# Four matmuls on constants ahead of each batch's sums, and new tables of steps, in a streaming-encoder block on eight cores

## The chip, the cores and the metric

The kernel runs on the eight cores of one Trainium2 chip. Each core computes one batch element of eight, with the same program and without talking to the others. The time is device microseconds of the slowest core.

## The reference

For each batch element (4096 tokens, width 1024, one layer) the reference computes:

```python
h = rmsnorm(x, norm_g)
q, k, v, z_a, u_b, v_b, z_b, g_a, g_b = split(h @ w_in)       # 1024 -> 5632
# stick-breaking attention, 8 heads of 64, causal (before = s_idx < t_idx)
z = q @ k.T * 64 ** -0.5
log_keep = where(before, log_sigmoid(-z), 0)
log_stick = reverse_cumsum(log_keep) - log_keep
w = where(before, exp(log_sigmoid(z) + log_stick), 0)
y_a = (w @ v) * silu(z_a)
# spatial gating, chunks of 128 tokens, 8 groups of 64
y_b = gelu(u_b) * (w_spatial @ layernorm(gelu(v_b)) + b_spatial) * silu(z_b)
merged = sigmoid(g_a) * (y_a @ w_up_a) + sigmoid(g_b) * (y_b @ w_up_b)
out = rmsnorm(x + merged @ w_out, final_norm_g)
```

## The kernel before, in words

Three kinds of work run beside each other on every core. The **fills** are all the dense matmuls: phase A transposes the normalised input and projects it to q, k, v and z_a (L680 to L717, 8 matmuls of 128x512 to a group), phase B does the spatial gating, the merge gates, the up and output projections (L731 to L777). The fills use three PSUM banks `ps` in turn; a fill step is half of an 8-matmul group or a whole smaller one. They are the 1065 steps "f" of TensorE's table.

The **attention** works on units of 128 keys by 512 queries for a pair of heads, 576 in all. For each unit TensorE computes scores into one of two PSUM slots `lp` (`pe_z`, L810 and, on the diagonal, L816 for the mask); ScalarE turns them to sigmoids of the negative score in a ring of 28 slots in SBUF (`act_sig`, L1040); VectorE multiplies each with its predecessor (L1390), which gives running products of the "keep" shares over a segment of 4 to 16 units. Of each segment's last product ScalarE takes the logarithm (`act_ln`, L1050), and TensorE sums these logarithms over keys and over earlier segments by matmuls with constant triangular matrices (`pe_c`, L826, 128x512 each, into an `lp` slot): these are the **sums**. ScalarE's Exp of a sum (`act_x`, L1056) gives the factor X, with which VectorE scales the segment's ring slots, four at a time (L1398). The **outputs** (`pe_o`, L844) multiply the scaled slots by the differences of v. VectorE then applies the gate (L1413).

Segments are handled in 43 **batches**, with 76 segments and so 76 sums in all. The list `ENT` sets the order of scores and sums on TensorE: up to eight score units of the next batch, then all the sums of the batch before, then the rest of the scores. There are 652 such steps, "a" in TensorE's table; the outputs are 144 steps, "o".

What interleaves the three kinds is a table for each queue, written out as text: `PE_ORDER`, `ACT_ORDER`, `DVE_ORDER` and `SP_ORDER` (SyncE's queue of loads and stores: "f" for the fills' weights and inputs, "q", "z", "d" and "y" for the attention's). Each letter takes the next step of its own stream, so a table can shift one stream against another but can't change the order within one. Every engine works through its table in order and waits with semaphores at each step. GpSimd has no table: it follows the fills (powers of -0.5, output stores). `BY_VECTOR` lists the PSUM banks that VectorE empties in place of ScalarE.

A step of sums first waits until its `lp` slot has been read (`pe_slot`, two steps back in `ENT`) and then for the logarithm. The constants (identity, triangular and mask matrices) lie in the SBUF tile `cstb` from early on; its columns 512 to 1024 hold parts of them. TensorE's units of work are named in the profile by the line of the matmul: L697 and L700 for phase A, L731 v, L737 u and z, L744 the merge gates, L767 the up projections, L777 the output projection.

Of the kernel before, what the change touches and what calls it, by code (L numbers as in the profile page):

```python
# [34 lines left out]
PE_ORDER = unpacked(
    "43f2a2f3a3fa22f2a5f2a10f2a2f2a4f2a10f2a4f2a4f2a4f2a8fafa4faoa2f2a2fo2f2a2fo2a3fo2a3f2a2f2a4f2a4f2a5f"
    "3ao2aoa2o10f2a2f2a4fafa3f2a2f2a3f2a7f2a3fa2fa2f2o2afo2a3fo2f2a5f2a3f2a2f2a7f2a2f2a5f3o2a3f2a3f2a3f2a"
    "4fafa6f2a4f2afo4f2aof2a3fo2a2f2a3f2a7f2a2f2a4f2o2a3f2a3fo2a3f2a3f2a3f2a5f2a2f2a4f2o2a3fo2a3f2a3f2a2f"
    "2a2f2a3f2a6f2a3f2afo2f2ao2fo2a3fo2a3f2a2f2a2f2a5f2a9f2a2f2a4f2o2ao2ao8a3f2a3fafa2f2a4f2o2a3f2o2a3f2a"
    "3f2a2f2a2f2a6f2a2f2afo2fo2a3f2o2a3f2a2f2a4f2a3f2a5fo2a3f2o2a2f2a6f2a6f2a2fao3f2a3fo4a3f2a3f4a2o2afo"  # L40
    "2a2f2a3f2a3fa2f2a5f2o2a3f2a3f2a3f2a6f2a2f2ao3fo2a3fo2a2f2a2f2a3f3a2f2o2a3f2a3f2a3f2a7f2a2f2aoafa4f2o"
    "2a2f2a6f2a7f2a2faof2a3fo2a3f2af4a4f2af2a4fo2a3f2o2a3f2a2f2a2f2a4f3a3f2o2a3fo2a3f2a3f2a3f2a4f4ao2fo2a"
    "fo2a3f2a4f2a2f2a5fa2f2afaofa3f2o2a3f2a4f2a7f2a2f2a2f2a2of2a3fo2a2f2a2f3a3fa3faf2a5f2o2aof2a3f2a3f2a"
    "3f2a6f2af2ao2f2a3f2o2a3f2a2f2a2f2a4faf2a3fo2a4f2o2a3f2a4f2a2f4a2f2a3f2a4f2o2a3fo3a4fa4f3a3fafa2fa4f"
    "3ao2f2afo2a2fo2ao3afa2f2a4f4aofo2a3fo2a3f2a3f2a3f2a2f2a3f3af2o2a3f2o2a3f2a3f2a3f2a2f2a4f2a3f2a5fo2a"
    "3f2o2a2f2a6f2a3f2a6f2a5f2a2fao3fo2afo2aoafa2f2af4a5f2a2f2a5f2o2a3fo2a3f2a3f2a2f2a2f2a3f2a5fa2f2a3f2o"
    "2a3f2o2a3f2a2f3afa2f2a3f2a6f2a2f2a2foaoa3fo2a3fo2a3f2a6f2a4f2a3f2a2f2a2fao3fo2afo2ao7afa3f2a3f2a2f2a"
    "4f2o2a3f2o2a3f2a3f2a2f2a2f2a3f2a5faf2a3f2o2a3fo2afo2a3f2a2f2a3f2a3f2a6fafa2f2a2o2a2f2a3f2o2a4f2a3f2a"
    "5f2a3f2a4fa2f2ao2f2a2fo2aoao8afa5fa2fa2f2aoao2a3fa2o3f2a6fa6f4o32f")
ACT_ORDER = unpacked(  # L50
    "2re2re2r3er2er6erer3ae2aea4er3ere2a2e2aere2are2ae2a3e2aere2aere2a2eae3aer5araeae5ae2are2ae2a2er2a2e"
    "9ara3e2ae2aer2ae6aereae3a2e6aer2ae2re3aerae2ae2ar6aeaere3a2e3ar2a2rea2e4aer2aeaer9aereae3ae2ar2e2ae"
    "2a2e4ae4ae4ae6a2e4ae2ae2ae2ae4ae4aeaea2e2ar2ear2e3a3r2are2ra2eae3rear2e3a2e2are3reae19aeae3a2e4a2e4a"
    "e6aere4a2e8ar3ar2ar3a2era2era3era2e2r2aea2e2ra2eae2r2ar2a2er2arare5a3er6ae2ae5aeae2ae2ae2ae6aere2ae"
    "2ae4ae4ae6ar3ar3ar2a2e3a2r2eaere2a2e2ra2e2rea2e2rerae2aeaer2a2r2a3earae2ae10ae2ar2ae2ae6a2e2ae2ae3ar"
    "ae2ae6ae7ar3ar3ar2a2ear2a3e2re2a2e2r2a4ra2ereraer4ae2a2e2r2ae2a3er3arae7aeae4a2e4aear5a2e4a2e4ae2ae"
    "7arar3ar3a2e6ar2e2ara2rae2a3ra3e2ra2eae3r2aer2e2area2eaer3aer12ae6ae4a2e4aear3ae4ae4a2e4a2e8ar3ar2ar"
    "3a2era2era2r2ae3ra2e2rea2e3re3aea2e2rae4a3ear2ae3ar8aeae2ae2ae2ae2ae4arar3a2e2ae2ae8ar6ar2ara2e2ara"
    "2e2ae2r2e2a2e2ra2e2rea2e3r4ar2er3aea2erer2ae2ae16aeae3aer4a2e4ae2ae4a2e2ar4ar6ar2ar5ara2e4ar2ae2ra2e"
    "ra2r2e2a3e2ra2eae3r2area2e2aea2e2r2ar2are19a3e2aea2e2ae2a5e4r")  # L60
DVE_ORDER = unpacked(
    "6re3re4rer3e2re2r7e2r2e2re2pepep3e2r2erer2p2ep2e6r2e2pe2repe2p2epe2rpeprerp2epep3erx2eryx2erxyexrepy"
    "pepy3p2r3pe2rp2e2p3xyrx2eryp5epepr2er2pepepe2prpex2e2xey2rxerepyrper2per2prepe2per2erp2exe2xr2py2pe"
    "2pe2re2p2rerepep2erx2erx3exrperepy3pe4p2rp2exrx2erexpe2pe2pype2p2epepe2p2exex2ex4py2pepepepe2pepepep"
    "3exexe2xpr3pryr3pe3r2pe3r2pe7rpe9rperp6r2e2r2xr2x3rpy2rp2rp2rprp4e3rprpe2pepr2pxpx2e2xpr2py2p2epr3pe"
    "per2pep2er2x2e2xr2py2p2eperpeprpepererexexexr2p2r2p2erprp3rp7rprxe3rxe3rprprpy3rp4rerprp3rp3rp3rp3r"
    "2xexrp2rp2rpr3p2er2erp2rp2exrx2eprpy4p2er2p3eprxexexr3pepepr3p2er2x2eprpy2pepepe2re2pererprx2r2e2xp"
    "3r2p4rp3r2p4re3rpe9rp4rx2erx2rpre2ryp2rp2rp2rp2r2pr2p4e3rprpx2e2xr2epepr5pepeprpe2xexpr3peypeperpepe"
    "pr2p2er3x2epr3pepeprepre2pe2rep2rx2e2xrp3ryp4rpre2rep8rper2prp3rp4rprp3r2xerx2rp3re2rp2re2rp2rprp4e"
    "3r2prpe2per3x2epry5p2epr2pep2eprxexexr5p2epr3p2er2epre2xexeper2pyrerpeprprpr2pr3p2eprxe2re2x4rp3rpre"  # L70
    "p4re2rprprp3rp4rpe2rp3rp4rerp3rerp4rxrx2e2xepe2ry2rpepepr5pepeprpxp2x5p2epr2p3epr3p2er4x4pyp2eprpep"
    "2erpeprpe2pererexexexr2p2r2p2e2r3pe3rpe4rp3rpre6rerp8rp4rxer3x2rp3rey2rp2rp2rpe2rpr2p4e3rprpepexrpx"
    "2expr5pepepr3pepeprepep2eprxexe2xprepypep2e2r2pe4peprepre2peperx2rx2e2x2rprp2r2p4rp3rpre6reper2prp3r"
    "p4rerp4rp2rp2rxer3x2rp2ry2rp2rpr2pepr3e2rpr2pepeprpxpx2e2xper3p2epr5peper3pepepre2x2e2xpr3epyrp2epr"
    "2pe2pe2per2perpreprepxrx2r2e2xe2p3r2prp3rp3rprep3rpe3rprp4rp4rpe2rp7rx2erxe2x2rpy2rp2rp2rpr2pepr3e2r"
    "2pr2pxp3x11p4xy2er3er2er2er2er2er2erer3e2r2ere3r2e2r")
# [1500 lines left out]
```

## Time and profile before

| | |
|---|---|
| time, median of 3 runs | 1624.25 us (1541.71, 1636.65, 1624.25) |
| the profiled execution's own time | 1547.02 us |
| its span on the slowest core (core 4) | 1542.6 us |
| spans of the eight cores | 1512.8 to 1542.6 us |
| TensorE busy | 1347.5 us, 7409 matmuls |
| VectorE, ScalarE, GpSimd busy | 1196.8, 1141.2, 144.7 us |
| moved by DMA | 227.79 MB |

The profile shows one execution on its slowest core. A matmul's own duration overlaps that of the next; what a stream of them costs is the group's busy time divided by its count. PEld is the weight load beside the matmul. The granted clock is the share of the full TensorE clock. A wait is put down to the engine and line that ended it.

### The profile page before, as it was taken

Reading aid. Unit: us, or ns where it says so; the run is one execution under the profiler, and the core shown is the slowest. Engines: PE = TensorE matmul, PEld = TensorE weight load, DVE = VectorE, ACT = ScalarE, POOL = GpSimd, SP = SyncE. Lnnn points to the kernel's source line nnn. Section 1 sums busy time; section 2 is a strip of 40 time slices with the busy share of each in tenths; the row PEclk is TensorE's granted clock in tenths of the full one; section 3 lists DMA queues with packets and bytes.
Section 4 is the critical chain, followed back from the end, with each engine's and each line's share of the span. In section 5 each row is a group of like instructions: output and inputs, shape, how many; then the busy total and the mean of one; then the engine's idle time right before and its main releaser. Section 6 shows DMA issues by size and latency. Waiting matters only on the chain.

```text
span 1542.6 us, 26810 instructions; the slowest of 8 cores (1512.8 to 1542.6 us)
## 1 busy us (share of the span) xinstructions
PE 1347.5 (87%) x7409; PEld 566.1 (37%) x7543; DVE 1196.8 (78%) x1677; ACT 1141.2 (74%) x1420; POOL 144.7 (9%) x153
## 2 busy tenths in 40 slices
...
GB/s 221 159 164 176 170 142 122 152 188 127 111 187 85 170 187 124 104 165 179 131 112 199 147 102 155 175 118 99 152 177 135 114 197 141 109 162 157 151 143 96
DMA packets 95103, 227.79 MB, mean 148 GB/s; under 512 B 24816, under 2 KB 56048, under 8 KB 87792
## 3 DMA queue, kind: packets, MB, share of 16 engines
...
## 4 chain that ended last, share of the span: by engine, by line
PE 55%; issue 11%; ACT 11%; DVE 10%; DMA 10%; SPq 1%; POOL 1%; DVEq 0%; ACTq 0%; POOLq 0%
PE ps L744 11%; PE lp L810 7%; PE ps L844 7%; PE ps L697 6%; PE ps L767 5%; PE ps L777 5%; ACT ring L1040 4%; DMA U<-x 4%; DVE ring L1398 4%; PE ps L737 3%; PE lp L826 3%; PE ps L731 3%; PE ps L700 2%; DMA U<-w 2%; ACT L L1050 2%
## 5 line engine op out<-in xcount | busy, mean ns | idle before, releaser
L1040 ACT ACTIVATE ring<-lp 128x1024 f16<-128x1024 f32 x576 | 565.2, 1028 | 183.5 <-PE lp L810 135.4
L1390 DVE TENSOR_TENSOR ring<-ring 128x1024 f16<-128x1024 f16 x500 | 342.3, 687 | 100.4 <-ACT ring L1040 88.6
L1398 DVE TENSOR_TENSOR ring<-ring,X 128x4096 f16<-128x4096 f16 x144 | 325.4, 2285 | 49.5 <-ACT X L1056 49.4
L810 PE MATMUL lp<-q,kT 64*128 64x512 bf16 x1152 | 214.6, 416 | 52.1 <-ACT ring L1040 41.0
L744 PE MATMUL ps<-U 128*128 128x512 bf16 x993 | 244.5, 387 | 14.1 <-DVE U L1130 4.4
L697 PE MATMUL ps<-U 128*128 128x512 bf16 x739 | 179.6, 390 | 13.0 <-DVE U L1236 3.7
L844 PE MATMUL ps<-ring,dvb 128*64 128x512 f16 x1152 | 153.2, 398 | 27.9 <-DVE ring L1398 27.2
L744 PEld LDWEIGHTS ps<-U 128*128 128x128 bf16 x1024 | 94.6, 99 | 147.4 <-issue 51.9
L767 PE MATMUL ps<-U 128*128 128x512 bf16 x486 | 124.2, 393 | 17.6 <-DVE U L1313 6.2
L810 PEld LDWEIGHTS lp<-q,kT 64*128 64x128 bf16 x1152 | 68.3, 138 | 188.9 <-issue 186.4
L777 PE MATMUL ps<-U 128*128 128x512 bf16 x498 | 117.7, 383 | 5.0 <-DMA U<-w_s 3.5
L737 PE MATMUL ps<-U 128*128 128x512 bf16 x496 | 114.8, 379 | 2.3 <-issue 1.0
L697 PEld LDWEIGHTS ps<-U 128*128 128x128 bf16 x768 | 72.4, 100 | 107.9 <-issue 35.6
L1474 POOL TENSOR_TENSOR st<-st,nh 128x1 f32<-128x1 f32 x32 | 24.2, 755 | 814.4 <-DVE st L1371 814.2
L844 PEld LDWEIGHTS ps<-ring,dvb 128*64 128x64 f16 x1152 | 59.9, 112 | 109.1 <-issue 77.1
L1056 ACT ACTIVATE X<-lp 128x1024 f16<-128x1024 f32 x76 | 75.7, 1018 | 26.7 <-PE lp L826 26.7
L1283 DVE TENSOR_TENSOR U<-ps,U 128x512 f16<-128x512 f32 x116 | 77.4, 685 | 19.4 <-PE ps L767 18.4
L826 PE MATMUL lp<-L,cstb 128*128 128x512 f16 x272 | 75.9, 402 | 18.2 <-ACT L L1050 17.9
L1050 ACT ACTIVATE L<-ring,tiny 128x1024 f16<-128x1024 f16 x76 | 84.5, 1143 | 2.5 <-DVE ring L1390 2.0
L767 PEld LDWEIGHTS ps<-U 128*128 128x128 bf16 x512 | 47.7, 100 | 82.7 <-issue 35.6
L777 PEld LDWEIGHTS ps<-U 128*128 128x128 bf16 x512 | 47.8, 98 | 69.5 <-issue 17.5
L737 PEld LDWEIGHTS ps<-U 128*128 128x128 bf16 x512 | 47.5, 98 | 63.1 <-issue 10.2
...
## 6 DMA issues: line engine op xcount, KB each, us to landing
...
```

The costliest lines, as they stand in the source:

```text
L697: ins = e.matmul(ps, lhsT=W1[:, c, col:col + 128], rhs=hT1[t % 2][:, c, :], start=(c == 0), stop=(c == 7))
L737: ins = e.matmul(ps, lhsT=w[:, c, m * 128:(m + 1) * 128], rhs=hT3[:, c, :], start=(c == 0), stop=(c == 7))
L744: ins = e.matmul(ps, lhsT=w[:, o + c * 128:o + (c + 1) * 128], rhs=hT3[:, c, :], start=(c == 0), stop=(c == 7))
L767: ins = e.matmul(ps, lhsT=w[:, o + c * 128:o + (c + 1) * 128], rhs=(ya3 if kind == "pa" else gs3)[:, c, :], start=(c == 0), stop=(c == 3))
L777: ins = e.matmul(ps, lhsT=mT3[:, c, b * 128:(b + 1) * 128], rhs=w[:, c, :], start=(c == 0), stop=(c == 7))
L810: ins = e.matmul(ps[:, hh * 512:(hh + 1) * 512], lhsT=kT[HP[hh], p, base + i:base + 128 * G:G], rhs=qb[ch % 4][HP[hh], :], start=True, sto ...
L826: ins = e.matmul(ps[:, hh * 512:(hh + 1) * 512], lhsT=nLater if j == s else nOnes, rhs=Lb[j % 3][:, hh * 512:(hh + 1) * 512], start=(j == ...
L844: ins = e.matmul(OB[HP[hh], :], lhsT=dvb[b % 2][:, r0 + i, hh * 64:(hh + 1) * 64], rhs=ring[:, slot(k), hh * 512:(hh + 1) * 512], start=fi ...
L1040: e.activation(out=ring[:, slot(k), :], in_=ZP[TICK["z", k] % 2], func=AF.Sigmoid, scale=-0.125).then_inc(a_sig, 1)
L1050: e.activation(out=Lb[s % 3], in_=ring[:, slot(kl), :], func=AF.Ln, bias=tiny).then_inc(a_ln, 1)
L1390: e.tensor_tensor(out=ring[:, slot(k), :], in0=ring[:, slot(k - 1), :], in1=ring[:, slot(k), :], op=ALU.mult).then_inc(v_pr, 1)
L1398: e.tensor_tensor(out=ring[:, k:k + 4, :], in0=ring[:, k:k + 4, :], in1=Xb[s % 4].unsqueeze(1).to_broadcast([128, 4, 1024]), op=ALU.mult). ...
```

## The change

In front of the first sum of each batch, in the `lp` slot that the sum will use, TensorE runs four matmuls of 128x512 with the identity on columns 512 to 1024 of the constants. Each starts a new accumulation, and the sum's first matmul overwrites what they leave; nothing reads it. The four tables of steps are replaced. They hold as many steps of each letter as before; `ENT`, the batches and `BY_VECTOR` are the same. Of the tables the beginnings stand here, and the code whole.

```diff
 PE_ORDER = unpacked(
-    "43f2a2f3a3fa22f2a5f2a10f2a2f2a4f2a10f2a4f2a4f2a4f2a8fafa4faoa2f2a2fo2f2a2fo2a3fo2a3f2a2f2a4f2a4f2a5f"
-    "3ao2aoa2o10f2a2f2a4fafa3f2a2f2a3f2a7f2a3fa2fa2f2o2afo2a3fo2f2a5f2a3f2a2f2a7f2a2f2a5f3o2a3f2a3f2a3f2a"
...
+    "43f2a2f4a4f2a24f2a12f2a2f4a14f2a4f2a4f2a4f2a7f2a3fafoa2f2ao4faoa2f2a3fo2a3f2a4f2a4f2a4f2a5f3aoao2a2o"
+    "10f2a2f2a4f2a4f2a2f2a3f2a7f2a3fafa2f2o2a2fo2a3fof2a3f2a5f2afafa6f2a2f2a4f2of2a3fo2a3f2a2f2a3f2a8f2a"
...
 ACT_ORDER = unpacked(
-    "2re2re2r3er2er6erer3ae2aea4er3ere2a2e2aere2are2ae2a3e2aere2aere2a2eae3aer5araeae5ae2are2ae2a2er2a2e"
...
+    "2re2re2rer4er5er2er4ae2ae2a5er2er3e2a2er4aere2a3e2aere2aere2a2eae3ae5ar2aerae6aeraeae2a2er2a2e9ara3e"
...
 DVE_ORDER = unpacked(
-    "6re3re4rer3e2re2r7e2r2e2re2pepep3e2r2erer2p2ep2e6r2e2pe2repe2p2epe2rpeprerp2epep3erx2eryx2erxyexrepy"
...
+    "6re3re5r4e2re2r6e2r3e2re3pepe2p3e2r2erer2ep4e5rpre2pe2repepepe2rpeprerp2epepex3eyxerxy2erxryepre2pyp"
...
 SP_ORDER = unpacked(
-    "29fq4d3fq5fq6fq3f4d4fq4fy6fyfzfyz2f4dqy2zq3fyf2d2fzyfz6fq4fy2fz3f2dyq2fz10f2dyqz13fqf2dfy2fz3fqf2dyf"
...
+    "29f4d2q8fq3fq6f4d3fq5fy3fzy3fyz2f4dqzy2fzq3fyf2d2fzyfz3fq7fy5fz2dyq2fz10f2dqyz10fq3f2dyfz6f2dqyfz8f"
...
@@ -820,6 +820,9 @@
     def pe_c(e, s):
         first = SBS[s][6]
         ps = pe_slot(e, TICK["c", s])
+        if s == SB_OF[SBS[s][4]][0]:
+            for j in range(4):
+                e.matmul(ps[:, 0:512], lhsT=ident, rhs=cstb[:, 512:1024], start=True, stop=True)
         for j in range(first, s + 1):
             e.wait_ge(a_ln, j + 1)
             for hh in range(2):
```

## Rows read from the trace of the kernel before

**Rows 1.** The list of cores: span, mean granted clock.

```profile
core 4: 1542.6 us, clock 0.959
...
die 0 (median of its cores): 1522.5 us, clock 0.968
die 1 (median of its cores): 1524.3 us, clock 0.967
```

**Rows 2.** The page, busy times of the engines and chain that ended last.

```profile
PE 1347.5 (87%) x7409; PEld 566.1 (37%) x7543; DVE 1196.8 (78%) x1677; ACT 1141.2 (74%) x1420; POOL 144.7 (9%) x153
...
PE 55%; issue 11%; ACT 11%; DVE 10%; DMA 10%; SPq 1%; POOL 1%; DVEq 0%; ACTq 0%; POOLq 0%
```

**Rows 3.** Waits: engine line waited for, us in total, times, longest us.

```profile
ACT ring L1040 <- PE lp L810: 135.4, 109, 4.4
...
PE lp L810 <- ACT ring L1040: 41.0, 49, 7.8
...
PE ps L844 <- DVE ring L1398: 27.2, 25, 2.1
ACT X L1056 <- PE lp L826: 26.7, 29, 3.1
...
PE lp L826 <- ACT L L1050: 17.9, 16, 2.7
```

**Rows 4.** Busy time by stretch, between the sums of batches 7, 12, 33, 42.

```profile
core 4: us, PE busy (x) PEld busy (x) DVE busy (x) ACT busy (x) POOL busy (x), PEclk, DMA share, GB/s
415.00:571.50 156.50, 147.78 (x823) 61.61 (x836) 139.40 (x194) 129.77 (x165) 11.64 (x10) 0.97 0.45 155
571.50:1180.90 609.40, 536.05 (x2884) 217.50 (x2935) 509.74 (x737) 487.22 (x602) 51.58 (x42) 0.96 0.41 142
1180.90:1486.90 306.00, 275.53 (x1481) 113.49 (x1507) 266.84 (x373) 243.21 (x299) 26.50 (x20) 0.96 0.42 143
```

**Rows 5.** Timeline, first matmul of the sums of batches 7, 12, 33, 42.

```profile
415.10 1.24 PE L826 MATMUL lp<-L,cstb 128*128 128x512 f16 x5
...
571.54 1.03 PE L826 MATMUL lp<-L,cstb 128*128 128x512 f16 x4
...
1180.87 1.49 PE L826 MATMUL lp<-L,cstb 128*128 128x512 f16 x3
...
1486.92 1.24 PE L826 MATMUL lp<-L,cstb 128*128 128x512 f16 x5
```

**Rows 6.** Groups by line, mean ns of one and idle time before.

```profile
L744 PE MATMUL ps<-U 128*128 128x512 bf16 x993 | 244.5, 387 | 14.1 <-DVE U L1130 4.4 <-issue 2.5 <-DVE ring L1398 1.8
...
L777 PE MATMUL ps<-U 128*128 128x512 bf16 x498 | 117.7, 383 | 5.0 <-DMA U<-w_s 3.5 <-DVE U L1366 0.5 <-issue 0.5
L737 PE MATMUL ps<-U 128*128 128x512 bf16 x496 | 114.8, 379 | 2.3 <-issue 1.0 <-ACT U L911 0.8
...
L826 PE MATMUL lp<-L,cstb 128*128 128x512 f16 x272 | 75.9, 402 | 18.2 <-ACT L L1050 17.9
...
L737 PEld LDWEIGHTS ps<-U 128*128 128x128 bf16 x512 | 47.5, 98 | 63.1 <-issue 10.2
```

**Rows 7.** Timeline around the sums of two batches, [idle before <-releaser].

```profile
597.11 2.19 ACT L1050 ACTIVATE L<-ring,tiny 128x1024 f16<-128x1024 f16 x2
...
598.40 1.63 PE L826 MATMUL lp<-L,cstb 128*128 128x512 f16 x6 [1.49 <-ACT L L1050]
...
603.02 1.05 PE L844 MATMUL ps<-ring,dvb 128*64 128x512 f16 x8 [1.23 <-DVE ring L1398]
...
1323.88 1.63 PE L826 MATMUL lp<-L,cstb 128*128 128x512 f16 x6
```

**Rows 8.** Four stretches at the lower clock, by the columns of rows 4.

```profile
604.30:611.10 6.80, 5.76 (x23) 1.81 (x24) 6.80 (x10) 4.07 (x5) 0.00 (x0) 0.50 0.12 24
...
sum 23.80, PE 19.82 PEld 6.52 DVE 23.44 ACT 11.99 POOL 0.00; mean PE 4.95 PEld 1.63 DVE 5.86 ACT 3.00 POOL 0.00
```

**Rows 9.** Waits of SyncE's own queue.

```profile
SPq L603 <- PE ps L767: 323.1, 56, 12.4
```

More of the change, by code:

```diff
@@ L35 @@
 PE_ORDER = unpacked(
-    "43f2a2f3a3fa22f2a5f2a10f2a2f2a4f2a10f2a4f2a4f2a4f2a8fafa4faoa2f2a2fo2f2a2fo2a3fo2a3f2a2f2a4f2a4f2a5f"
-    "3ao2aoa2o10f2a2f2a4fafa3f2a2f2a3f2a7f2a3fa2fa2f2o2afo2a3fo2f2a5f2a3f2a2f2a7f2a2f2a5f3o2a3f2a3f2a3f2a"
-    "4fafa6f2a4f2afo4f2aof2a3fo2a2f2a3f2a7f2a2f2a4f2o2a3f2a3fo2a3f2a3f2a3f2a5f2a2f2a4f2o2a3fo2a3f2a3f2a2f"
-    "2a2f2a3f2a6f2a3f2afo2f2ao2fo2a3fo2a3f2a2f2a2f2a5f2a9f2a2f2a4f2o2ao2ao8a3f2a3fafa2f2a4f2o2a3f2o2a3f2a"
-    "3f2a2f2a2f2a6f2a2f2afo2fo2a3f2o2a3f2a2f2a4f2a3f2a5fo2a3f2o2a2f2a6f2a6f2a2fao3f2a3fo4a3f2a3f4a2o2afo"
@@ L41 @@
[L41 to L49, printed above, removed]
-ACT_ORDER = unpacked(
-    "2re2re2r3er2er6erer3ae2aea4er3ere2a2e2aere2are2ae2a3e2aere2aere2a2eae3aer5araeae5ae2are2ae2a2er2a2e"
[L52 to L60, printed above, removed]
@@ L61 @@
-DVE_ORDER = unpacked(
-    "6re3re4rer3e2re2r7e2r2e2re2pepep3e2r2erer2p2ep2e6r2e2pe2repe2p2epe2rpeprerp2epep3erx2eryx2erxyexrepy"
[L63 to L76, printed above, removed]
@@ new lines @@
+    "43f2a2f4a4f2a24f2a12f2a2f4a14f2a4f2a4f2a4f2a7f2a3fafoa2f2ao4faoa2f2a3fo2a3f2a4f2a4f2a4f2a5f3aoao2a2o"
+    "10f2a2f2a4f2a4f2a2f2a3f2a7f2a3fafa2f2o2a2fo2a3fof2a3f2a5f2afafa6f2a2f2a4f2of2a3fo2a3f2a2f2a3f2a8f2a"
+    "3f2a4fo2afoa3fafof2a2f2a2f2a5f2a4f2a6f2o2a3fo2a3f2a2f2a3f2a3f2a4f2a2f2afo2f2a3f2o2a3f2a3f2a2f2a2f2a"
+    "3f2a5f2af2aoaoaf2a3f2o2a3f2a2f2a4f3a3fa3f3afa3f2o2a3fo2a3fo3a4f3a3f2af2a6f4a2o2a2o5afa3f2af2a5f2af2a"
+    "o2f2a3f3o2a3f2a3f2a5f2a2f2ao2f2a3f2o2a2f2a2f2a4f3a2fo2afo2a3f2a4f2a6f2a3f2afoao2aoa3f2a2f2a7fa2f2ao"
@@ new lines @@
+    "3f2a3fo4a3f2a3f4a2of2a3fo2a3f2a2f2a2fa2f2a4f2o2a3f2a3f2a3f2a5f2a2f2ao2f2a3f2o2a2f2a2f2a4f3a2fo2afo2a"
+    "3f2a4f2a4f2a6f4ao2a2f2o2a3f2a2f2a6f2a7fa2f2aof2a3f2o2a2f2a2f4af2a3f2aof2a2f2a3f2o2a2f2a2f2a4f3af2o2a"
+    "3fo2a3f2a3f2a3f2a5f4ao2fo2a3fo2a3f2a2f2a2f2a5fa2f2a4fo2a3f2o2af2a5f2a5f2a9f4a2o2a2fo2a4fafa2f2af2a4f"
+    "afafa3fo2a3f2o2a3f2a3f2a3f2a3f2a5f4ao2fo2a3fo2a3f2a3f2a2f2a2f2a3fa2f2a5f2o2a3f2o2a4f2af6af2a2f2a4f2o"
+    "2a3fo2a2fa3fa4f2afa3fafa2fa4f3a3fofaf3ao2ao2aoafa6f2a5f4ao4f2o2a3f2a3f2a3f2a3f2a3f2a4faf2a3f2o2afao"
@@ new lines @@
+    "2aoa9f2a3f2a4f2af2a3fo2a3f2o2a3f2a3fa4fa4f2a2fafa2f2a3f2a2f2a3fa2f2a2f2a3f2o2fo2a3fo2a3f2a3f2a3f2a5f"
+    "2a2f2a5f3o2a3fo2a3f2a3f2afafa2f2a3f2a5fa2f2a3fo2aof2a3f2o2a3f2a8f2a4f2a3f2a2f2a2f2a2of2a3f2o6a3f2a2f"
+    "3afa3fa2f2a5f2o3f2o2a4f2a3f2a3f2a3f2a3f2a3f2a5f2a2f2ao2ao2ao2a4fo7f2a4f2a2f4a3fa3f2a2fo2f2o2ao2a2f2a"
+    "8f3a2fa2f2a2fafa3f4ao3f2aofafa3f2o8f2a5fa7f4o32f")
+ACT_ORDER = unpacked(
+    "2re2re2rer4er5er2er4ae2ae2a5er2er3e2a2er4aere2a3e2aere2aere2a2eae3ae5ar2aerae6aeraeae2a2er2a2e9ara3e"
+    "2ae2are2ae6aereae3a2e6are2a2reae3aerae2aear7aere3a2e2ae3ar2a2r3e3ar2aeae2are11a2er2a2eareae2ae2a2e4a"
+    "e6ae2ae6ae2ae6a2e6a2e6ae4ae3a3e2a2er3a2e2ar2ae3r2ae2a3ra3e2rar2ar3e4aerar5a3e2r18a2e4a2e4a2e6aear3a"
+    "2e4ae4ae7ar2ar3ar3a2e4a2ra2e2a2era2e2re2aea2e2ra2eae2r2ar2a2er2arare5a3er4a2e8aeae3a2e4aear5a2e4a2e"
+    "4ae4ae7ar2ar2ar3a2e4a2r2a2eara2e2a2e2ra2e2rea2e2rerae2aeaer2a2r2a3e2are2ae14aer4ae4ae4a2e4a2e8aer2ae"
+    "2ae7ar2ar3ar2a2e2a2ra2eaer2earer2are3r2e3aer2a3r2aea2e2aer2eaearar2ae6ae2ae2ae2ae2ae2ar6a2e4a2e4a2e"
+    "8ar2ar3ar3a2e8ar2ar2e2a2r2ae3ra2r3e2a2e2rer2ar3e2area2eaer3aer12a2e6a2e2ae2ar2ae2ae2ae2ae4a2e8a2r3ar"
+    "5a2earar2e2a2r2ae3ra3e2ra2eae3rarea2e2area2eareae4ar4a2e4ae2ae2ae2ae6a2re2ae2ae2ae6ar3ar2ar3a2e2ar2a"
+    "3e2re2a2e2rea2e2rea2e2rar3a2r2e4ae2a2erer4a2e14a2e2aer2a2e2ae2ae2ae2ae3ar5ar8a2rar3a2e5a2rarera2e3a"
+    "2e2r2a3e2ra2eae3rarea2e2area2earar5aer6a6e2ae2a5e4r")
@@ new lines @@
+DVE_ORDER = unpacked(
+    "6re3re5r4e2re2r6e2r3e2re3pepe2p3e2r2erer2ep4e5rpre2pe2repepepe2rpeprerp2epepex3eyxerxy2erxryepre2pyp"
+    "e2p2r3pe2rp2e2p3xryrx2epy5epep2r2e3p2epe2prpexexexey2rxereprypre3prperepe2pr3erpexexexpr3py2pepep2re"
+    "p2r2erp2erxerx2exp3erpyrpe3pe3peprxr2exexer2pery2pe2pe2pep2e2p2epx2e2x2e3pype4pe2pe2p2e2p2x3e2xpe2py"
+    "2p2e2pe2pe2pr2p2rper2xe2re2xp3r2p4ryre2rprprp3rp4rer2prp3rp2r2e3rp3rprp4xrp2rpy2rpr3peprp3e2rprpepep"
+    "rxexe2xr2pypepepr2pepeprx2exexpr3peper3p2er2x2eprpy2pepeperperperpe2rxr2x2er5p3r2p7rprxe3rxe3rprprpy"
+    "3rp4rerprp3rp3rp3rp3r2xexrp2rp2rprp3ere2rprpepepr2x2eprpy2pepeprpep2eprxexexr4peper3p2er2x2eprpy2pep"
+    "eperperperperprp2rx2e2x2p3r4p4rp3rp4re3rp2re7rp4rx2er2x2rpey3rp2rp2rp2rp2r2pr2peprpx3e3rx2exper3pepe"
+    "pr4p2er3x4pyp2eprpepeprpep2er3x4pep3e2r2pe2p2erpe2rerxe2xprpr2eyr4p3rp4rere2r2p5re3rprp3r2xrx4rperpr"
+    "p3rp2rpre2rp4re2rp2rprp4e3rprexe2xrepepyr5p2er3p3epr2pe3xepr4p2epr2peperp2eprp2exerx2e2xrperyp2r3pr"
+    "2pr5p2ep2xere2rxp4rp3r2pre6reprprp3rp4re2rp3rp4rerp3rerp5rx4e3x4rpeyepr5p2epr4pep3xepr2p3epr4p2er3p"
+    "2erpe2x3e2xp2rpypepe2peprererpre2prpr2p2er3x2e3r2p4rp3rprep4re2rprp4rp5re4rp2rp2rerp4rp2rpe2rpr4e4rx"
+    "2e3xpr2epr2py3p2epr5p2er2p3exexrx2expr5p2erp2epre2peprere2perpe3r2x2e2xrp3ryp4rp3r2pe7reperpr2p3rp4r"
+    "perprp3rp2rp2r2xer2x2rp2rp2rp2rprp3ere2rprpe2pepr4pxex2e2xpr2epyr2pepepr2p2er3pepeperpep3er2xe2xrpe"
+    "2pe2prperepepre2rpr2pr2e3perx2r3x4rpy3rprep4re2rprprp3rp4rperprp3rp4r2erp2rpe2rp2rp2rxrx3e2xerp3r7p"
+    "4xy2er3er2er2er2er2er2erer3e2r2ere3r2e2r")
```

4 lines of the change are left out of this document (2 added, 2 removed).

## The prediction

> **What bounds the kernel now.** I read five views in this order. The list of cores comes first: the slowest core spans 1542.6 us at a mean granted TensorE clock of 0.959, and the two dies are within 2 us of each other, so the execution is an even one [rows 1]. The line of busy times and the chain that ended last come next [rows 2]: TensorE is busy 87% of the span, VectorE 78%, ScalarE 74%, and the chain lies 55% on TensorE, 11% in its "issue" time and 11% and 10% on ScalarE and VectorE. So no engine is full all the time: TensorE carries about two thirds of the path (0.55 + 0.11 = 0.66), and the rest are short turns in which it stands and waits for one of the others.
>
> The view of waits names these turns [rows 3]. TensorE stood 41.0 us for the ring's sigmoids (L1040), 27.2 us for the scalings (L1398), and 17.9 us, in 16 waits, for ScalarE's Ln in front of the sums (L826). The waits go the other way too: ScalarE stood 135.4 us for scores of L810 and 26.7 us, 29 times, for the sums themselves. The last one matters here. There are 76 sums; where ScalarE waited for one, whatever TensorE does ahead of it makes that wait longer.
>
> The stages differ [rows 4]. The sums of batch 7 begin at 415.1 us, of batch 12 at 571.5, of batch 33 at 1180.9 and of batch 42 at 1486.9 [rows 5]. Between the first two TensorE is busy 147.78 of 156.5 us, 94%; between 571.5 and 1180.9 it is 536.05 of 609.4, 88%; between 1180.9 and 1486.9 it is 275.53 of 306, 90%.
>
> **The added matmuls.** There are 43 batches, so 4 x 43 = 172 matmuls of 128x512 bf16. The nearest rows of that shape are the gate and output projections: L737 took 114.8 us for 496, 0.231 us each, L744 took 244.5 for 993, 0.246 each, and the sums at the very place took 75.9 for 272, 0.279 each [rows 6]. The last two hold stretches at the lower clock and stalls, so I take 0.231: 172 x 0.231 = 39.8 us of TensorE time, at most 172 x 0.279 = 48.0. A group's four cost 0.93 us. Their weight loads (L737: 98 ns each) are 0.1 us against 0.23 and lie beside the matmuls; without that cover they would add 172 x 0.098 = 16.9 us. The constants are in SBUF from the start of the attention, so there is no DMA and no new wait; they take the slot that the sums wait for anyway.
>
> The page "TensorE: Matmul & The Clock Gate" of the Trainium skill, section "Back-to-back issue gap", gives some 131 ns a matmul for a sustained stream of N=512. By it the 172 would be an estimated 22.5 us, not 39.8; the rows of this trace, at 231 ns, do not agree with it, and the measurement decides.
>
> **What hides them.** They run before the wait for Ln. The timeline at 597 us shows the good case [rows 7]: two Ln from 597.11, and the sums at 598.40 after 1.49 us of standing; four matmuls fit into that and cost nothing. At 1323.88 the sums start right behind L744 with no idle: there the whole 0.93 us is in front of them, and ScalarE's Exp, queued in order behind its Ln, comes later by as much; behind that are the scalings of VectorE, then TensorE's outputs. The 16 Ln waits bound the cover: nothing to 16 x 0.93 = 14.9 us. Some stand inside a batch, between its first sum and its second, where the four are already done; I take half, 7.4. So 32.4 us are uncovered.
>
> **What of it is on the path.** The uncovered part moves all later work of TensorE, and its later waits for ScalarE and VectorE shrink by it where these are not moved themselves. I take TensorE's share of the chain, 0.66: 32.4 x 0.66 = 21.4 us; 17.8 by 0.55, 32.4 if all of it counts.
>
> **The clock.** Where TensorE stood for a turn or two around a sum, the granted clock fell to its lower level, 1.2 GHz. Four such stretches (the first shows a share of 0.50) last 23.8 us together, and TensorE is busy for 19.82 us in them [rows 8]. The one at 604.3 follows idle times of 1.49 and 1.23 us [rows 7]. At 2.4 GHz this work takes half: 9.9 us, on the path 6.5. The four matmuls fill the first of these gaps only, so I give back half of it, 3.3 us. The ends are nothing, and all stretches at half clock in the span: (1 - 0.959) x 1542.6 = 63.2 us lost, x 0.87 busy x 0.66 = 36 us.
> The same page, section "What's actually happening", says that activity releases a throttle that is the default. By that rule all added activity helps, and the result would be the clock rival below.
>
> **The tables.** BY_VECTOR, all counts of steps and thus each instruction and DMA are the same; the interleaving is not. In TensorE's table I counted the fill steps (half of an 8-matmul group or a 4-matmul one, so 0.93 us) that stand before the first sum of a batch: batch 7: 323 before, 317 after; batch 12: 435 and 403; batch 25: 665 and 627; batch 33: 826 and 791; batch 42: 1027 and 1026. So the attention runs ahead of the fills by some 30 to 40 steps from batch 12 on, and pays it back between 33 and 42. By stretches, on TensorE: from 7 to 12 there are 26 fill steps fewer and five groups more, 147.8 - 24.2 + 4.7 = 128.3 us; ScalarE has 129.77 there [rows 4] and binds, with the present 8.7 us of idle about 138.5, 18 less than now. From 12 to 33: 3 steps fewer, 21 groups more, +16.7, of which none to all is covered. From 33 to 42: 34 steps and nine groups more, 275.5 + 31.6 + 8.4 = 315.5, 9.5 over the present 306 even if TensorE never stands, 40 over it with the present idle time. The front: 0.9. Together -18 + (0 to 16.7) + (9.5 to 40) + 0.9 = -8 to +40, middle +16. I set the tables themselves at nothing beside the matmuls' sum and keep these ends for the range.
> SyncE's table is remade too: the attention's loads move with the fills. Its queue mostly waited for TensorE (323.1 us at L603, for a free weight buffer [rows 9]), so an issue moved by a step or two lands under that cover; if the cover is gone, each late piece is a wait like the present 3.5 us before L777 [rows 6]. GpSimd has no table; its pow and stores follow the fills.
>
> **The sum.** 39.8 - 7.4 = 32.4, x 0.66 = 21.4, less 3.3: +18.1 us, 1.17% of the profiled execution's 1547.02. That is 1565 against 1547. The median shown is 1624.25, 5% above the profiled execution, in runs of the same program from 1541.71 to 1636.65; the ratio, carried to the median, gives 1624.25 x 1.0117 = 1643. The runs lie at two levels, so the range must take in both, as the three will again fall on either.
>
> **Rivals.** *TensorE binds at the end (slower).* The fills held back until batches 33 to 42 meet a TensorE that is 90% busy. It decides if the idle time there, 30.5 us, cannot shrink because it is made of turns with ScalarE and VectorE: +40 us in all, 1587 on the profiled level, 2.6%. For it: ScalarE's 26.7 us before the sums says that in 29 cases the sum was the late one. Against: 7 to 12 gives 18 back. 0.24.
> *The clock comes back.* The low stretches go; up to 36 us return against 21.4: 1547 + 21.4 - 36 = 1532, -1%. For it, [rows 8]; against, most idle time stands at L810 and L844, after the sums, where nothing is added. 0.13.
> *It does nothing.* The matmuls fall into idle time that would be there anyway (195 us of TensorE's span), and the result is 1547 plus or minus 8. 0.08.
> *The tables gain.* The early 18 us stay, the end costs its least (9.5 less the 0.9 and the middle covered: -8) and two thirds of the clock's 36 return: -32, 1515, over 2% faster. It needs three things at once. 0.05.
> The forecast itself has 0.50.
>
> **How the numbers follow.** A measurement of this kernel can tell about 2%, 31 us, from no change. The forecast, the clock and the idle case lie inside: 0.50 + 0.13 + 0.08 = 0.71. Slower 0.24, faster 0.05. The range goes from the low level with the clock rival, 1541.71 - 5 = 1537 by leaving out the lower part of that case, to the high level with three quarters of the slower rival, 1636.65 + 29 = 1666. On one level alone the forecast's own range is -5 to +35 us.
>
> **What would show it.** L826 with 172 more matmuls of its kind at 0.23 us, 40 us more TensorE busy time; ScalarE's wait before L1056 well above 26.7 us, up to 27 x 0.93 more; the Ln wait of TensorE down from 17.9 to under 11; the mean clock of the slowest core up by about 0.005; the first sum of batch 12 earlier than 571.5 us, and the stretch to batch 42 longer than 306 at over 95% busy. I am wrong if the span falls while the clock does not rise, or if the clock rises by 0.02 or more.

## The result, and the profile after

The change makes the kernel slower: the ratio to the kernel before is 1.0257, with a 95% interval of 1.0213 to 1.0300. In times: 1541.71 us is the lowest of before, and the changed kernel ran in 1575.04 to 1590.32 us with a median of 1582.98. On 1542 us the ratio is a loss of 39.6 us (33 to 46 by the interval). The median of before (1583.23, now of four runs) mixes two levels, near 1542 and near 1630, at which the same program runs; all four runs of the changed kernel lie at the lower one, and the ratios here compare that level alone.

The page of the changed kernel, its span, busy times and the chain that ended last:

```profile
span 1573.1 us, 27288 instructions; the slowest of 8 cores (1558.8 to 1573.1 us)
...
PE 1391.4 (88%) x7715; PEld 581.3 (37%) x7715; DVE 1198.4 (76%) x1677; ACT 1143.6 (73%) x1420; POOL 143.6 (9%) x153
...
PE 59%; ACT 12%; issue 10%; DVE 10%; DMA 7%; SPq 1%; DVEq 0%; ACTq 0%; POOL 0%; POOLq 0%
```

TensorE's busy time rose by 44 us against [rows 2], VectorE's and ScalarE's by 2. But 134 matmul records are missing from the trace of before on that core (7409 beside 7543 weight loads); on core 1, where both traces have them all, TensorE's busy time rose by 38 us, from 1350.5 to 1388.4. The list of cores shows where the clock went:

```profile
core 3: 1573.1 us, clock 0.968
...
die 0 (median of its cores): 1570.0 us, clock 0.973
die 1 (median of its cores): 1567.7 us, clock 0.970
```

Against [rows 1] the dies' medians are 47.5 and 43.4 us longer, and the clock is 0.003 to 0.005 higher. The slowest core of before was 20 us behind its neighbours, that of after only 3 to 5; so the loss on a typical core is larger than on the slowest, some 46 us. That is a comparison of one profiled execution with one other; the ratio above rests on all the runs.

Waits of the changed kernel (engine line waited for: us in total, times, longest us); L829 are the sums, L1059 Exp, L1401 the scalings, L847 the outputs:

```profile
ACT ring L1043 <- PE lp L810: 145.8, 117, 5.6
...
DVE ring L1401 <- ACT X L1059: 66.6, 35, 5.1
...
PE ps L847 <- DVE ring L1401: 34.6, 33, 2.6
ACT X L1059 <- PE lp L829: 27.5, 27, 4.5
...
PE lp L829 <- ACT L L1053: 8.8, 8, 2.4
```

Before, the second of these lines was:

```profile
DVE ring L1398 <- ACT X L1056: 49.4, 30, 5.1
```

TensorE's wait for Ln is halved against [rows 3] (17.9 to 8.8), ScalarE's wait for the sums is the same (26.7 and 27.5), and the waits further down the attention's chain are longer: scalings for Exp 66.6 where they were 49.4, outputs for scalings 34.6 where they were 27.2. The added matmuls are one group of the lines view:

```profile
L825 PE MATMUL lp<-cstb 128*128 128x512 bf16 x172 | 46.1, 392 | 0.1
```

46.1 / 172 = 0.268 us each. And the stretches between the first sums of batches 7, 12, 33 and 42, to be laid beside [rows 4]:

```profile
core 3: us, PE busy (x) PEld busy (x) DVE busy (x) ACT busy (x) POOL busy (x), PEclk, DMA share, GB/s
414.00:565.10 151.10, 134.25 (x752) 55.06 (x751) 124.59 (x169) 121.58 (x146) 6.45 (x2) 0.94 0.32 107
565.10:1182.50 617.40, 555.17 (x2993) 225.28 (x2991) 503.96 (x712) 480.98 (x587) 54.03 (x46) 0.96 0.42 143
1182.50:1517.00 334.50, 308.56 (x1693) 126.62 (x1694) 291.96 (x425) 260.48 (x335) 32.33 (x24) 0.99 0.44 151
```

The first stretch lost 26 steps of fills and all three engines have less to do in it (VectorE 14.8 us less), but it is only 5.4 us shorter: no engine is full in it. The last stretch took 34 steps more and is 28.5 us longer.

### The profile page after: what moved, and what is told of

Same layout as the page of the kernel before. It is cut to its first block, busy times and chain, and to the rows that moved or that the text cites. A ratio compares the mean times of both kernels' runs of the same rounds, so it can differ in the third digit from the quotient of the medians.

```text
span 1573.1 us, 27288 instructions; the slowest of 8 cores (1558.8 to 1573.1 us)
## 1 busy us (share of the span) xinstructions
PE 1391.4 (88%) x7715; PEld 581.3 (37%) x7715; DVE 1198.4 (76%) x1677; ACT 1143.6 (73%) x1420; POOL 143.6 (9%) x153
## 4 chain that ended last, share of the span: by engine, by line
PE 59%; ACT 12%; issue 10%; DVE 10%; DMA 7%; SPq 1%; DVEq 0%; ACTq 0%; POOL 0%; POOLq 0%
PE ps L744 12%; PE ps L697 8%; PE lp L810 7%; PE ps L847 7%; PE ps L767 6%; DVE ring L1401 4%; PE ps L777 4%; PE ps L737 4%; ACT ring L1043 4%; PE ps L700 3%; DMA U<-w 2%; PE ps L731 2%; PE lp L829 2%; ACT L L1053 2%; ACT X L1059 2%
## 5 line engine op out<-in xcount | busy, mean ns | idle before, releaser
L1401 DVE TENSOR_TENSOR ring<-ring,X 128x4096 f16<-128x4096 f16 x144 | 324.8, 2285 | 66.8 <-ACT X L1059 66.6
L847 PE MATMUL ps<-ring,dvb 128*64 128x512 f16 x1152 | 154.2, 401 | 35.8 <-DVE ring L1401 34.6
L744 PEld LDWEIGHTS ps<-U 128*128 128x128 bf16 x1024 | 93.4, 98 | 139.4 <-issue 40.8
L697 PEld LDWEIGHTS ps<-U 128*128 128x128 bf16 x768 | 71.3, 99 | 102.9 <-issue 29.4
L847 PEld LDWEIGHTS ps<-ring,dvb 128*64 128x64 f16 x1152 | 61.1, 113 | 117.3 <-issue 85.4
L1477 POOL TENSOR_TENSOR st<-st,nh 128x1 f32<-128x1 f32 x32 | 27.5, 859 | 806.6 <-DVE st L1374 806.3
L1059 ACT ACTIVATE X<-lp 128x1024 f16<-128x1024 f32 x76 | 75.4, 1021 | 27.8 <-PE lp L829 27.5
L829 PE MATMUL lp<-L,cstb 128*128 128x512 f16 x272 | 70.6, 390 | 8.9 <-ACT L L1053 8.8
L767 PEld LDWEIGHTS ps<-U 128*128 128x128 bf16 x512 | 47.0, 98 | 73.0 <-issue 23.0
L928 ACT ACTIVATE U<-ps 128x512 f16<-128x512 f32 x99 | 58.4, 601 | 20.7 <-PE ps L744 19.8
L777 PEld LDWEIGHTS ps<-U 128*128 128x128 bf16 x512 | 47.4, 98 | 69.3 <-issue 17.4
```

Of the source, the lines that this page charges most:

```text
L697: ins = e.matmul(ps, lhsT=W1[:, c, col:col + 128], rhs=hT1[t % 2][:, c, :], start=(c == 0), stop=(c == 7))
L744: ins = e.matmul(ps, lhsT=w[:, o + c * 128:o + (c + 1) * 128], rhs=hT3[:, c, :], start=(c == 0), stop=(c == 7))
L767: ins = e.matmul(ps, lhsT=w[:, o + c * 128:o + (c + 1) * 128], rhs=(ya3 if kind == "pa" else gs3)[:, c, :], start=(c == 0), stop=(c == 3))
L777: ins = e.matmul(ps, lhsT=mT3[:, c, b * 128:(b + 1) * 128], rhs=w[:, c, :], start=(c == 0), stop=(c == 7))
L847: ins = e.matmul(OB[HP[hh], :], lhsT=dvb[b % 2][:, r0 + i, hh * 64:(hh + 1) * 64], rhs=ring[:, slot(k), hh * 512:(hh + 1) * 512], start=fi ...
L1059: e.activation(out=Xb[s % 4], in_=ZP[TICK["c", s] % 2], func=AF.Exp, scale=-1.0).then_inc(a_x, 1)
```

## Experiments

**1. One part at a time.** The theory going in was that the matmuls are the loss; the rival, that the tables are.

`e1_tables_only`, the new tables without the matmuls:

```diff
         ps = pe_slot(e, TICK["c", s])
-        if s == SB_OF[SBS[s][4]][0]:
-            for j in range(4):
-                e.matmul(ps[:, 0:512], lhsT=ident, rhs=cstb[:, 512:1024], start=True, stop=True)
```

> The changed kernel without the four matmuls: the new tables alone. Matmul theory (the added TensorE time is the whole loss, the tables are worth nothing): level with the kernel before, ratio 0.995 to 1.005, TensorE busy back at 1351 us from 1391. Tables theory (the order made anew gives the loss, the matmuls lie mostly in waits): 1.015 to 1.025. A mixed case, half and half: about 1.01.

Measured: 1.0184 (1.0150 to 1.0218), 28 us. The tables theory holds: the larger part of the loss is there without the matmuls.

`e2_four_only`, the old tables with the matmuls:

```diff
         ps = pe_slot(e, TICK["c", s])
+        if s == SB_OF[SBS[s][4]][0]:
+            for j in range(4):
+                e.matmul(ps[:, 0:512], lhsT=ident, rhs=cstb[:, 512:1024], start=True, stop=True)
```

> The kernel before with the four matmuls and the old tables. Matmul theory: 1.020 to 1.030, all 40 us of TensorE time on the path. Tables theory: 1.005 to 1.01, since the matmuls fill part of the 17.9 us in which TensorE waited for Ln and other idle turns. If the new tables were made to suit the matmuls, this one is slower than the changed kernel: over 1.03.

Measured: 1.0134 (1.0079 to 1.0189), 20.7 us, between the two theories. Its waits show where the loss is passed on, and the last line what the 172 matmuls took:

```profile
DVE ring L1401 <- ACT X L1059: 64.7, 33, 5.9
ACT X L1059 <- PE lp L829: 44.5, 36, 3.2
...
PE lp L829 <- ACT L L1053: 6.1, 9, 1.8
...
L825 PE MATMUL lp<-cstb 128*128 128x512 bf16 x172 | 48.7, 409 | 0.0
```

Compared with the kernel before, TensorE waits 11.8 us less for Ln (so much of the matmuls was covered), ScalarE 17.8 us more for the sums, and VectorE 15.3 us more for Exp. The two parts alone make 28 + 21 = 49 us and together 39.6. So on the new tables the matmuls cost 1.0257 - 1.0184, 0.73% or 11 us (3 to 20 by the two intervals); since they cost 12 to 29 us on the old ones, that they are cheaper on the new is likely but not shown. The waits of `e1_tables_only` fit it:

```profile
PE lp L826 <- ACT L L1050: 22.2, 32, 3.5
ACT X L1056 <- PE lp L826: 14.6, 17, 1.7
```

In the new order ScalarE waits 12 us less for the sums than in the old, and TensorE twice as often for Ln (32 times where it was 16). That is room for the matmuls, in an order that by itself loses 28 us.

`e3_four_narrow`, the changed kernel with the matmuls' columns cut:

```diff
-                e.matmul(ps[:, 0:512], lhsT=ident, rhs=cstb[:, 512:1024], start=True, stop=True)
+                e.matmul(ps[:, 0:64], lhsT=ident, rhs=cstb[:, 512:576], start=True, stop=True)
```

> The changed kernel with its four matmuls cut from 512 to 64 columns: as many instructions and weight loads, about an eighth of the streaming. Theory that the price is the streaming time: close to the tables-only kernel, at most 0.4% above it (172 x about 0.06 us = 10 us at most, part of it covered). Theory that the price is in instructions, weight loads or the position in front of the sums: close to the changed kernel, 1.02 or more.

Measured: 1.0217 (1.0163 to 1.0271), 0.33% above the tables alone and 0.4% below the full width. The intervals of all three overlap, so this one does not decide.

`e4_eight_old`, the old tables with eight:

```diff
-            for j in range(4):
+            for j in range(8):
```

> The old tables with eight matmuls in place of four: 80 us of added TensorE time. Linear theory (each one is on the path in full): twice the loss of the kernel with four, near 1.05. If waits absorb the first ones, the second four cost more than the first four. If the path's share of 0.66 is a constant: 53 us, 1.034, with the four at 1.017.

Measured: 1.0320 (1.0295 to 1.0344), 49 us. Against the predicted TensorE times of 39.8 and 79.6 us the path's share is 20.7 / 39.8 = 0.52 for the first four and (49.3 - 20.7) / 39.8 = 0.72 for the second. By these midpoints the first four find cover that the second four no longer do, but the interval of the four is wide enough for a constant share as well: 0.66 gave 53 us against 49. The linear theory (1.05) is refuted.

**2. Which part of the tables.** Old and new tables agree at a point just before the sums of batch 6 in how many steps of every kind have been taken (TensorE 122 attention, 291 fill and 21 output steps), so they can be spliced there. (The 317 fill steps that the expectation names are those before the sums of batch 7.)

`e5_new_front` has the new order up to it and the old after it:

```diff
 PE_ORDER = unpacked(
-    "43f2a2f3a3fa22f2a5f2a10f2a2f2a4f2a10f2a4f2a4f2a4f2a8fafa4faoa2f2a2fo2f2a2fo2a3fo2a3f2a2f2a4f2a4f2a5f"
...
+    "43f2a2f4a4f2a24f2a12f2a2f4a14f2a4f2a4f2a4f2a7f2a3fafoa2f2ao4faoa2f2a3fo2a3f2a4f2a4f2a4f2a5f3aoao2a2o"
...
```

> No added matmuls. New tables up to the work of batch 6 (317 of 1065 fill steps), the old ones from there on; the two agree there in how many steps of each kind have been taken. Theory that the tables' loss comes from the attention running ahead of the fills later: only the front's loss is seen, about +8 us, ratio 1.005, and the rest of the batches stay 8 us behind the kernel before. Theory that the front sets off the rest: 1.015 or more.

Measured: 1.0059 (1.0024 to 1.0093), 9 us.

`e6_new_rest` is the counterpart, with that first line left as it was and the new order from batch 6 on:

```diff
 PE_ORDER = unpacked(
     "43f2a2f3a3fa22f2a5f2a10f2a2f2a4f2a10f2a4f2a4f2a4f2a8fafa4faoa2f2a2fo2f2a2fo2a3fo2a3f2a2f2a4f2a4f2a5f"
...
-    "4fafa6f2a4f2afo4f2aof2a3fo2a2f2a3f2a7f2a2f2a4f2o2a3f2a3fo2a3f2a3f2a3f2a5f2a2f2a4f2o2a3fo2a3f2a3f2a2f"
+    "4fafa6f2a4f2afo4f2aof2a3fo2a2f2a3f2a7f2a2f2a4f2o2a3f2a3fo2a3f2a3f2a3f2af2a2f2afo2f2a3f2o2a3f2a3f2a2f"
...
```

> The counterpart: old tables up to batch 6, the new ones after, no added matmuls. Later-part theory: about +20 to +33 us, ratio 1.013 to 1.021, with TensorE's idle time between the sums of batches 7 and 12 near 19 us where it was 8.6, and the stretch from 33 to 42 near 334 us where it was 301.5. Front theory: under 1.005.

Measured: 1.0164 (1.0109 to 1.0220), 25 us. The two together make 34 us, the whole 28; the difference lies inside the intervals. The rest carries the larger part of the loss, the front about a quarter of the sum. Medians over the eight cores of the time between the first sums of two batches, and in brackets TensorE's idle time in it (us):

| | old | tables only | new rest |
|---|---|---|---|
| 7 to 12 | 156.2 (7.7) | 147.2 (19.3) | 147.3 (18.8) |
| 12 to 33 | 608.2 (66.7) | 615.5 (68.5) | 614.4 (70.0) |
| 33 to 42 | 301.7 (25.3) | 334.3 (28.6) | 334.5 (28.4) |

In 33 to 42 the work grows and the idle time hardly does; in 7 to 12 TensorE's work shrinks by 19.4 us, the stretch only by 9.0, and the rest turns into idle time. (These are single profiled executions and typical cores: by them the new tables alone lose 41 us, where the time of the slowest core, over all runs, is 28 us longer.)

**3. Is it TensorE that binds?** All matmuls of phase B on 128 of 512 columns, with each set of tables.

`e7_thin_old` (the same cut in v, u, z, the merge gates, the up and the output projections):

```diff
                     ins = e.matmul(
-                        ps, lhsT=w[:, o + c * 128:o + (c + 1) * 128], rhs=hT3[:, c, :],
+                        ps[:, 0:128], lhsT=w[:, o + c * 128:o + (c + 1) * 128], rhs=hT3[:, c, 0:128],
                                    start=(c == 0), stop=(c == 7))
```

> Old tables, no added matmuls; all matmuls of phase B (L731, L737, L744, L767, L777) run on 128 columns in place of 512, so most of what they compute is left out; everything else as before. It takes about 3/4 of their streaming away and shows how fast the other engines' work goes. Theory of turns: the stretch between the sums of batches 7 and 12 hardly falls below 140 us from 156, since VectorE is busy 139 us in it. Theory that TensorE alone sets the pace: it falls by more than half of what the matmuls lose there.

> The same thin matmuls with the new tables. Theory of turns (what the fills taken out of 7 to 12 give back is limited by VectorE and ScalarE, and TensorE's work sets the price of the fills put into 33 to 42): here the two tables come out within 10 us of each other over the whole span instead of 28 or more, as VectorE's and ScalarE's work moves with the fills and TensorE's no longer counts. Theory that the new order itself makes worse waits between the engines: the gap of 28 to 40 us stays.

`e8_thin_new` is the same edit on the new tables. One run each: 1477.16 and 1512.84 us. The same three stretches, first of old tables, then of new:

```profile
core 7: us, PE busy (x) PEld busy (x) DVE busy (x) ACT busy (x) POOL busy (x), PEclk, DMA share, GB/s
413.20:561.80 148.60, 101.98 (x838) 55.23 (x837) 136.60 (x191) 127.82 (x163) 11.07 (x9) 0.86 0.48 162
561.80:1131.40 569.60, 382.35 (x2937) 198.06 (x2936) 507.45 (x739) 486.80 (x605) 52.44 (x43) 0.78 0.45 152
1131.40:1415.30 283.90, 198.54 (x1506) 103.96 (x1506) 262.65 (x370) 238.16 (x296) 26.47 (x20) 0.80 0.43 152
```

```profile
426.20:564.90 138.70, 99.58 (x731) 49.02 (x732) 122.44 (x166) 119.02 (x144) 6.45 (x2) 0.82 0.35 114
564.90:1144.30 579.40, 389.03 (x2906) 198.83 (x2906) 502.70 (x714) 480.08 (x589) 53.85 (x46) 0.78 0.44 153
1144.30:1455.20 310.90, 213.08 (x1658) 114.31 (x1658) 289.78 (x425) 256.90 (x333) 32.53 (x24) 0.79 0.46 161
```

TensorE's busy time between 561.8 and 1131.4 us falls to 67% of the stretch, and the whole kernel gains only some 4%. The gap between the tables stays, 36 us, though by one run each. The stretch from 7 to 12 falls by 8 us against [rows 4], from 156.5 to 148.6, while TensorE's busy time there falls by 46: as the theory of turns expected, and VectorE is busy 136.60 us of it, 92%. That theory's other number, a gap of under 10 us, missed: with TensorE idle for a third of the time, the last stretch is still 27 us longer under the new tables. VectorE's busy time in it is 27 us longer too, 289.78 of 310.9 us, 93%: a fill step brings VectorE work with it, and with thin matmuls this stretch is VectorE's. That does not show what sets its length in the full kernel, where TensorE is busy 92% of it and VectorE 87% (291.96 of 334.5 us). It shows that VectorE stands close behind TensorE, so that a faster TensorE alone would not have taken the price of the moved fill steps away.

**4. Is it the size of the shift?** If it is, tables half way between old and new lose half.

`e10_half_way` puts each step at the mean of the times at which it ran in the two traces, and orders the steps by it:

```diff
 PE_ORDER = unpacked(
-    "43f2a2f3a3fa22f2a5f2a10f2a2f2a4f2a10f2a4f2a4f2a4f2a8fafa4faoa2f2a2fo2f2a2fo2a3fo2a3f2a2f2a4f2a4f2a5f"
+    "43f2a2f3a2fa12fafa14fafa10f2a2f2a2fafa11f2a4f2a4f2a4f2a7fafa3fa2fo2a2fao3fafao2f2a2fof2a2fafa2f2a4f"
...
```

> No added matmuls. Tables half way between the old and the new: each step is put at the mean of the times at which it ran in the traces of the two kernels, so the first sums of batches 12, 25 and 33 stand behind 417, 642 and 811 fill steps (old 435, 665, 826; new 403, 627, 791). Theory that the loss is made by how far the attention is ahead of the fills: half of the tables' 1.84%, ratio 1.007 to 1.012. Theory that single badly placed steps make it: no simple share; as bad as the new tables or worse (1.018 or more), since the half-way order was laid out for nothing, or near 1.00.

Measured: 1.1216 (1.1174 to 1.1259). `e11_against` is the same construction at -15% (its first line is `43f2a2f3a3fa25f2a2f2a10f2a2f2a4f2a10f...`):

> No added matmuls. The same construction the other way: each step is moved away from its time in the new order by 15% of the difference. If time is linear in the shift: 0.997. If the old tables are a local best for this work: 1.00 to 1.01.

Measured: 1.1404 (1.1348 to 1.1459). Both are far outside what any theory of the shift gives, and their traces and tables differ from those before in two other ways. The first rows here are two of the lines view of `e10_half_way`, Ln and Exp with their table loads:

```profile
L1054 ACT ACT_TABLE_LOAD x45 | 57.7, 1283 | 1.2 <-DVE ring L1394 0.4
...
L1060 ACT ACT_TABLE_LOAD x9 | 11.5, 1283 | 0.2
```

ScalarE loads a table 109 times there and 133 times in `e11_against`, at 1.283 us, where the kernel before and the changed one both have 87: sigmoids had slipped in between a batch's Ln and its Exp. That is 28 us more of ScalarE's time, beside a loss of 188 us, in the first, and 59 beside 216 in the second. `e12_half_87` takes it away by moving ScalarE's sigmoids behind the Exps. Its other three tables are those of the half way, and the minus line here is that of `e10_half_way`:

```diff
 ACT_ORDER = unpacked(
...
-    "e2a2e4ae5ae3ae6aeae5aeae4aeae4ae5aeaea2e2aerae2a2earara2re2aera2ra2e2raeraraeaeae2aea2r3aeareare15ae"
+    "e2a2e4ae5ae3ae6aeae5aeae4ae4aeae5aeaea2e2aerae2a2earara2re2aer2a2r2e2raeraraeaeae2aea2r3aeareare15ae"
...
```

> The half-way tables again, without the fault that their trace shows: 109 table loads on ScalarE where the old and new tables have 87, because sigmoids fell between a batch's Ln and Exp. Here ScalarE's steps that need the sigmoid are moved behind the Exps, which gives 87 loads. Theory that the shift of the attention against the fills makes the loss: 1.007 to 1.012, half of the new tables' 1.84%. Theory that the table loads made the half-way kernel slow but nothing else: the same, near 1.01. Theory that the exact order counts and every order not laid out as a whole is bad: well over 1.0184, with 28 us of loads gone from the 188 us of loss that leaves up to 1.10.

Measured: 1.1101 (1.1034 to 1.1168), with 87 loads: without the 28 us of loads the kernel is some 18 us faster. Its waits:

```profile
ACT ring L1044 <- PE lp L814: 206.2, 129, 10.9
...
DVE ring L1394 <- ACT ring L1044: 107.9, 93, 9.0
...
PE lp L830 <- ACT L L1054: 69.7, 36, 4.9
```

TensorE stands 69.7 us for Ln (17.9 before) and ScalarE 206.2 us for scores (135.4). Half of the shift costs six times the whole, so the size of the shift alone does not set the price. But the half-way tables are not only half way. They alternate more finely than both their parents: TensorE's table consists of 757 runs of one letter before, 755 in the new tables and 1008 half way (856 in `e11_against`), and a single fill step stands between two other steps 37, 49 and 192 times (119). This was not undone by itself. So these runs show that how the steps interleave can cost over ten per cent at a shift no larger than that of the new tables; they show neither which feature of it does, nor how the 28 us of the new tables split over single steps.

**5. Does the place of the matmuls count?** `e9_four_behind` has the old tables and four matmuls behind the sums, in front of the next scores:

```diff
         diag = base == 512 * qt
+        if TICK["z", k] > 0 and ENT[TICK["z", k] - 1][0] == "c":
+            for j in range(4):
+                e.matmul(ps[:, 0:512], lhsT=ident, rhs=cstb[:, 512:1024], start=True, stop=True)
```

> Old tables, four matmuls of the same kind for each batch but behind its sums, in front of the first scores that follow (168 in all). The old tables with the four in front of the sums gave 1.0134. Theory that the place counts, because in front of the sums they hold back Exp, the scalings and the outputs: 1.005 to 1.010 here. Theory that only the added TensorE time counts: 1.011 to 1.017, the same. Theory that the wait for Ln hides a part of them in front: slower here, 1.015 to 1.02.

Measured: 1.0067 (1.0004 to 1.0129), half of the 1.0134 in front, though the intervals overlap. The waits are further apart:

```profile
ACT X L1059 <- PE lp L829: 21.8, 25, 3.1
...
PE lp L829 <- ACT L L1053: 16.1, 15, 2.7
```

ScalarE's wait for the sums is 21.8 us, where the same four matmuls in front made it 44.5. In front of the sums the four hold back Exp; behind them they do not.

## Why the prediction was right or wrong

The measured median, 1583, lies in the stated range, but the forecast itself (+18 us, within 2%) missed: the ratio is past 2%, on the side that had 0.24.

**The added matmuls: right in size on the old tables, partly by offsetting terms.** The steps gave 21.4 us less 3.3 for the clock, 18.1; alone on the old tables they cost 20.7 (12 to 29 by the interval). The unit price was too low: 0.283 us a matmul there (48.7 / 172) and 0.268 in the changed kernel, for the 0.231 taken and an upper end of 0.279. The cover was too small in turn: 7.4 us of Ln waits were allowed, and TensorE's Ln wait fell by 11.8. ScalarE's wait before Exp was to rise by up to 25; it rose by 17.8 on the old tables, but in the changed kernel it stayed where it was (26.7 and 27.5), and there the matmuls cost 11 us (3 to 20). The Trainium skill's 131 ns for a stream (page "TensorE: Matmul & The Clock Gate", section "Back-to-back issue gap") is half of the measured 268. Of the 39.8 us the prediction put 21.4, a share of 0.54, on the path; the runs show 0.52 for the first four and 0.72 for the next.

**The clock: right in direction, and about in size.** Forecast was +0.005 on the slowest core, which went from 0.959 to 0.968; the dies' medians rose by 0.003 to 0.005. In the profiled executions the dies stand at 0.971 and 0.974 with the four on old tables, 0.968 and 0.967 without. The new tables alone lowered the clock, to 0.958 and 0.961, and the matmuls brought it back to 0.973 and 0.970. The Trainium skill's page "TensorE: Matmul & The Clock Gate", section "What's actually happening", says that activity releases the throttle; by that rule this is what added matmuls should do, and these traces agree. How much of the price on the new tables, 11 us, is due to the clock and how much to the order stays open.

**The tables at nothing: this is the step that failed.** They cost 28 us alone. The stretch accounts beside it named the right places and the wrong size in two of them. From 12 to 33, -0 to +16.7 was allowed and +8.0 came. From 33 to 42, 315.5 to 346 us was the span and 334.5 came. From 7 to 12 the account said 138.5 us, because ScalarE's 129.77 us of busy time would bind; it came to 151.1, with TensorE busy 134.25, VectorE 124.59 and ScalarE 121.58. ScalarE's own work went down with the fills, and no engine bound: the old order had 94% of TensorE's time full there, the new one 89%. The 18 us counted as a gain were 5.4. The front was set at +0.9 and cost about 9 (first sums of batch 7 at 413.1 us against 404.0, medians over the cores). The accounts, which hold the added matmuls too, had +16 as their middle, and that seemed to bear out the +18 of a sum without the tables. What they missed in the early stretch (12.6 us) and at the front (some 8 us) is about what the forecast lacks to the 39.6 measured.

**The rival with the right number was right in one place and lucky in the sum.** "TensorE binds at the end" gave +40 us and 39.6 were measured. Its condition, that the idle time from 33 to 42 can't shrink, came true: it was 25.3 us before and 26.0 after (medians over the cores; the 30.5 on the slowest core of before holds missing matmul records). But the sum meets the number only because its other terms erred both ways: 18 us of gain from 7 to 12 where 5.4 came, 16.7 of loss from 12 to 33 where 8.0 came, 40 of loss from 33 to 42 where 28.5 came, 0.9 at the front where it was 9. And TensorE is 92% busy in the last stretch, not over 95, with VectorE at 87%; that TensorE alone binds there is not shown, and thinning its matmuls left the gap between the tables at 36 us. "The clock comes back", "It does nothing" and "The tables gain" are refuted by the ratio.

**Of the median.** The number 1643 came from carrying the ratio to the median of before, 1624.25. From the profiled execution's 1547 the same steps gave 1565; the measured 1583 is 18 us above it.
